# One expert matrix split by rows, the final norm's weights spread on chip, and the output stored in four transfers

## What was changed

The down matrix of the last expert is loaded by three transfers, of partitions 0 to 111, 112 to 119 and 120 to 127, and its wait counts all three. The final norm's weights are fetched as one row of 4 KB into one partition; during experts 10 to 13 four products of a row of ones with 256 of the weights each spread them over 128 partitions in PSUM, and VectorE copies each quarter back over the weights' tile. The output goes out in four transfers of 128 rows and 512 columns: ScalarE issues the two left halves on its own queue, each right after it has made it, and SyncE the two right halves. The waits at the end count both queues. The part that runs only when an expert has more tokens than the kernel provides for gets the same wait (left out here).

```diff
@@ -984,6 +984,7 @@
         s_cst, s_mem, s_id, s_pk = sem("s_cst"), sem("s_ml"), sem("s_id"), sem("s_pk")
         s_x = [sem("s_xl0"), sem("s_xl1")]
         s_first = [sem("s_first0"), sem("s_first1")]
+        s_out0 = sem("s_out0")
         s_lb, s_wr, s_fw, s_out = sem("s_lb"), sem("s_wr"), sem("s_fw"), sem("s_out")
         s_gu = [sem("s_gu0"), sem("s_gu1")]
         s_w = [sem(f"s_w{i}") for i in range(11)]
@@ -1061,7 +1062,7 @@
 
         def expert_landed(m):
             s = RING[m % NR]
-            return s_w[s], 16 * (EARLY[s] + m // NR + 1)
+            return s_w[s], 16 * (EARLY[s] + m // NR + (3 if m == 3 * NE - 1 else 1))
 
         def planes(g):
 
@@ -1598,6 +1599,7 @@
 
             def turn_h(ex, h):
                 w.wait_ge(*at("h", ex, h))
+                w.wait_ge(*ever("fw", ex - 11))
                 if h:
                     w.wait_ge(*at("sil", ex))
                 elif ex:
@@ -1622,6 +1624,12 @@
                 if gathers(ex):
                     w.wait_ge(*at("x", ex // 4 + 1, gathers(ex)[-1][-1]))
                 e.matmul(B7[:, 0:256], four[rows, :], CG[rows, :], start=True, stop=True).then_inc(mark(pe_moe, ("in ct", ex)), 1)
+
+            def norm_weights(c0):
+                w.wait_ge(s_fw, 16)
+                w.wait_ge(*ever("fw", c0 - 1))
+                part = slice(c0 * 256, c0 * 256 + 256)
+                e.matmul(B6[:, 256:512], c("ones")[0:1, :], fw[0:1, part], start=True, stop=True).then_inc(mark(pe_moe, ("in fw", c0)), 1)
 
             scales(0, 0)
             gather_first()
@@ -1657,6 +1665,8 @@
                 if 0 < ex < NE - 2:
                     down(ex, 0)
                     down(ex, 1)
+                if 10 <= ex < 14:
+                    norm_weights(ex - 10)
                 if 0 < ex < NE - 4:
                     turn_c(ex)
             ex = NE - 1
@@ -2172,6 +2182,8 @@
                 w.wait_ge(*at("rstd", "end", t))
                 w.wait_ge(*at("weighed", t))
                 copy(done_[:, t, 0:512], weighed[:, t, :], scale=SS["end"][:, t:t + 1]).then_inc(mark(act_out, ("out", t, 0)), 1)
+                w.wait_ge(*at("out", t, 0))
+                e.dma_start(out[0, t * 128:t * 128 + 128, 0:512], done_[:, t, 0:512]).then_inc(s_out0, 16)
 
             w.wait_ge(*at("flag"))
             over = e.value_load(flagi[0:1, 0:1])
@@ -2880,6 +2892,10 @@
                     w.wait_ge(*at("y", m, 1))
                     w.wait_ge(*ever("combined", m - 1, 1))
                     copy(Ys[:, 512:1024], B5[:, :]).then_inc(mark(dve_moe, ("ys", m, 1)), 1)
+                if 10 <= m < 14:
+                    w.wait_ge(*at("in fw", m - 10))
+                    part = slice((m - 10) * 256, (m - 10) * 256 + 256)
+                    copy(fw[:, part], B6[:, 256:512]).then_inc(mark(dve_moe, ("fw", m - 10)), 1)
                 if m == 0:
                     turned_g(0)
                 turned_c(m)
@@ -2919,7 +2935,7 @@
                 stt(done_[:, t, 512:1024], acc[t][1][:, :], SS["end"][:, t:t + 1], fw[:, 512:1024], ALU.mult, ALU.mult).then_inc(
                     mark(dve_norm, ("out", t, 1)), 1)
 
-            w.wait_ge(s_fw, 16)
+            w.wait_ge(*at("fw", 3))
             weigh(0)
             end_mean(0)
             weigh(1)
@@ -3011,7 +3028,9 @@
                 if m in (0, NR):
                     e.dma_start(slots[RING[0]][:, 2048:4096], rows[:, 2048:4096]).then_inc(s_w[RING[0]], 16)
                     return
-                e.dma_start(slots[RING[m % NR]], rows).then_inc(s_w[RING[m % NR]], 16)
+                parts = (slice(0, 112), slice(112, 120), slice(120, 128)) if m == 3 * NE - 1 else (slice(0, 128),)
+                for part in parts:
+                    e.dma_start(slots[RING[m % NR]][part, :], rows[part, :]).then_inc(s_w[RING[m % NR]], 16)
 
             def first_half_of(m):
 
@@ -3062,17 +3081,17 @@
             for m in range(3, 3 * NE):
                 if m == NR:
                     w.wait_ge(*at("ranks out"))
-                    e.dma_start(fw, A["final_norm_w_2"].partition_broadcast(128)).then_inc(s_fw, 16)
+                    e.dma_start(fw[0:1, :], A["final_norm_w_2"].rearrange("(a n) -> a n", a=1)).then_inc(s_fw, 16)
                 expert(m)
 
             for t in range(2):
-                w.wait_ge(*at("out", t, 0))
                 w.wait_ge(*at("out", t, 1))
-                e.dma_start(out[0, t * 128:t * 128 + 128, :], done_[:, t, :]).then_inc(s_out, 16)
+                e.dma_start(out[0, t * 128:t * 128 + 128, 512:1024], done_[:, t, 512:1024]).then_inc(s_out, 16)
             w.wait_ge(*at("flag"))
             over = e.value_load(flagi[0:1, 0:1])
             with e.If(over > 0):
                 w.wait_ge(s_out, 32)
+                w.wait_ge(s_out0, 32)
                 for ex in range(NE):
                     if ex:
                         w.wait_ge(fp_down, 2 * ex)
```

## The program it belongs to

```python
def run_block(args):                      # one block of one expert's tokens
    toks, wts, e = args
    xb = x_pad[toks]
    hid = jax.nn.silu(xb @ w1[e]) * (xb @ w3[e])
    return (hid @ w2[e]) * wts[:, None].astype(xb.dtype)
...
x = x + hierarchical_moe(...)             # top-1 group, top-2 experts, 64 experts
return rmsnorm(x, final_norm_w)           # y * g, g has 1024 elements
```

## The kernel as it stood

| What | Value |
|---|---|
| median of 3 runs | 1531.18 us (1530.84 to 1533.78) |
| span of the profiled execution | 1530.3 us |
| the three timed runs | 1533.78, 1530.84, 1531.18 us |
| TensorE busy | 1434.5 us, 94% of the span |
| VectorE, ScalarE busy | 646.0 us (42%), 523.6 us (34%) |
| moved by the load queue | 494.14 MB, 79.2% of 16 engines' span |
| load of an expert matrix, issue to landing | 48.3 us (median) |
| store of half the output (512 KB), issue to landing | 3.5 us (median) |
| DMA in equal slices of 2.275 us from 1503.7 us on | 324, 281, 202, 158, 43, 0, 0, 7 GB/s |

### Its profile

The page is one execution under the profiler, slowest core; times in us unless marked ns, Lnnn a source line. Parts: engine busy times, 40 slices in busy tenths (PEclk is TensorE's granted clock), DMA queues, the critical chain, the costliest instruction groups (busy, mean ns, idle before and its releaser), DMA issues.

```text
span 1530.3 us, 21405 instructions
## 1 busy us (share of the span) xinstructions
PE 1434.5 (94%) x8881; PEld 874.4 (57%) x8881; DVE 646.0 (42%) x1536; ACT 523.6 (34%) x1160; POOL 0.2 (0%) x4
## 2 busy tenths in 40 slices
PE   7999999999999999999999999999889898888987
PEld 7787877798988888444444444444334434334332
DVE  5978778769677575322222222221212212122111
ACT  6668767777767653111010111100101000010112
POOL 0000000000000000000000000000000000000000
PEclk9999999999999999999999999999999999999999
DMA  8442643343433969999999999999999999999995
GB/s 285 166 165 85 220 163 141 112 162 133 168 115 107 341 226 380 363 429 427 428 427 427 427 428 425 428 427 427 428 426 427 428 427 427 429 425 429 427 428 219
DMA packets 71974, 495.56 MB, mean 324 GB/s; under 512 B 6304, under 2 KB 10816, under 8 KB 46656
## 3 DMA queue, kind: packets, MB, share of 16 engines
q1 hardware_dynamic: 71872, 494.14, 79.2%
HBM read 493.07 MB, written 1.05 MB: 323 GB/s over the span
## 4 chain that ended last, share of the span: by engine, by line
PE 64%; DMA 29%; DVE 4%; ACT 2%; issue 1%; another core or an unknown queue 0%; SPq 0%; DVEq 0%; ACTq 0%
DMA arena<-in_expert_w 25%; PE ps L1193 24%; PE ps L1567 8%; PE ps L1574 8%; PE ps L1595 5%; PE ps L1606 4%; DMA tenth<-in_expert_w 3%; PE ps L1190 3%; PE ps L1546 2%; DVE arena L2205 1%; PE ps L1171 1%; PE ps L1624 1%; PE ps L1525 1%; DVE w_lo L2205 1%; PE ps L1218 1%; DVE arena L2213 1%
## 5 line engine op out<-in xcount | busy, mean ns | idle before, releaser
L2202 DVE COPY arena<-ps 128x512 f32<-128x512 f32 (+3 forms) x230 | 122.8, 556 | 469.6 <-PE ps L1567 347.0
L1731 ACT ACTIVATE arena<-ps 128x512 f32<-128x512 f32 (+5 forms) x267 | 129.9, 494 | 528.2 <-PE ps L1595 310.3
L1567 PE MATMUL ps<-arena 128*32 128x512 f32 x1864 | 227.7, 605 | 47.0 <-DMA arena<-in_expert_w 46.6
L1574 PE MATMUL ps<-arena 128*128 128x512 f32 x504 | 246.9, 612 | 0.5 <-DVE arena L2202 0.5
L1731 ACT ACTIVATE w_hi<-arena 128x512 fp32r<-128x512 f32 (+4 forms) x348 | 203.6, 607 | 126.2 <-PE ps L1193 109.3
L2205 DVE TENSOR_TENSOR w_lo<-arena,w_hi 128x512 fp32r<-128x512 f32 (+4 forms) x332 | 206.4, 649 | 83.3 <-ACT w_hi L1731 82.8
L1606 PEld LDWEIGHTS ps<-arena 128*128 128x128 f32 x1024 | 129.1, 191 | 85.2 <-issue 82.4
L1193 PE MATMUL ps<-w_hi,hT_hi 128*128 128x512 f32 (+4 forms) x448 | 172.8, 386 | 3.1 <-DVE w_lo L2205 2.2
L1193 PE MATMUL ps<-w_hi,hT_lo 128*128 128x512 f32 (+4 forms) x448 | 166.6, 372 | 0.0
L1193 PE MATMUL ps<-w_lo,hT_hi 128*128 128x512 f32 (+4 forms) x448 | 166.2, 371 | 0.0
L1567 PEld LDWEIGHTS ps<-arena 128*32 128x32 f32 x1864 | 49.4, 110 | 186.1 <-issue 103.0
(11 more groups left out here) (198 smaller groups left out, 1426.9 us busy)
## 6 DMA issues: line engine op xcount, KB each, us to landing
arena<-in_expert_w SPq DMA_DIRECT2D x174, 2048.0 KB, 48.3
arena<-in_w_in SPq DMA_DIRECT2D x24, 2048.0 KB, 7.8
tenth<-in_expert_w SPq DMA_DIRECT2D x16, 2048.0 KB, 49.1
arena<-in_w_out SPq DMA_DIRECT2D x8, 1024.0 KB, 5.9
arena<-in_w_mem_kv SPq DMA_DIRECT2D x2, 2048.0 KB, 10.5
arena<-in_w_branch_hgrn SPq DMA_DIRECT2D x2, 2048.0 KB, 9.5
arena<-in_w_out SPq DMA_DIRECT2D x2, 2048.0 KB, 10.9
arena<-in_w_branch_mla SPq DMA_DIRECT2D x2, 2048.0 KB, 8.0
```

What stands on the lines that cost most here:

```text
L1567: o = e.matmul(B[32 * j:32 * j + 32, :], Xs[:, k, q:q + 32], plane(m, k), start=i == 0, stop=i == 1)
L1574: i = e.matmul(acc[t][h][:, :], CT[ex % 2][:, t * 128:t * 128 + 128], Ys[:, h * 512:h * 512 + 512], start=False, stop=False)
L1731: return e.activation(o, i, ACTF.Copy, scale=scale)
L2202: return e.tensor_copy(o, i)
```

## On the chip

Slower: a run takes 0.63% more time than it did.

The changed kernel takes 1541.94 us (1540.66 to 1543.45, 4 runs) against 1532.38 us (1530.84 to 1533.78, 4 runs) for the kernel before, run beside it: a ratio of 1.0063, 95% interval 1.0051 to 1.0075, so 9.6 us slower. Its profiled execution spans 1540.7 us, 10.4 us more than the 1530.3 us of before.

What follows compares the result with a forecast made beforehand. The prediction took the stream of matrices to set the pace through the experts, then a chain of dependent work; -1.2 us (weights' broadcast) and -0.2 us (output) made -1.4 us, so 1529.8 us, between 1528.0 and 1531.5.

Steps and rivals of the forecast that it cites:

- The step that failed: Last matrix's split: off the path, no cost; its product starts at 1516.93 us after the combining products, without a DMA wait.
- The term of -1.2 us for the weights' broadcast: Weights' fetch: 0.52 MB less at 427 GB/s, so every later matrix and the last up product come 1.2 us earlier.
- the empty stream: Between weights' fetch and first full stretch: stream runs empty, the 1.2 us are lost; with late output 1531.8 us; no own chance.
- the spreading products cost nothing: Four products spreading the weights fall where TensorE has room, 254.8 of 290 us busy; cost nothing.
- The term of -0.2 us for the output: Output at the end: first transfer 0.4 us earlier, last ones half-size, ScalarE's second half up to 0.6 us later; -0.2 in all.

## Afterwards

### Why the prediction was wrong

**The main cause.** The changed kernel took 1541.94 us, 9.6 us more than the kernel before, where 1.4 us less was forecast. The load of the last matrix in slices of 112, 8 and 8 rows makes the kernel slower by itself: put alone into the kernel before it gave a ratio of 1.0053 (1.0036 to 1.0070), and the whole change with only this split taken back gave 0.9998 (0.9988 to 1.0008). Where these slices are under way, other loads that are under way with them slow down too. From 1500 to 1510 us each busy transfer engine of the changed kernel moved 12 to 15 GB/s instead of 26, at a full share of busy time.

**Which property of the split.** With the last matrix in two slices of 64 rows each and nothing else changed the kernel is as slow (1.0049, 1.0032 to 1.0065), so neither the smallness of the 8-row slices nor an uneven load is needed. Three transfers cut by columns, each over 128 partitions, take the time of the kernel before (0.9998, 0.9988 to 1.0007). So do two transfers that read the matrix in HBM by halves and write them to all partitions (0.9998, 0.9988 to 1.0007). What decides is how the transfers cover the partitions that they write. The Trainium skill, page "SBUF — State Buffer", section "Door 1: The DMA port swizzle", states that partitions 0 to 63 reach only 8 of the 16 ports of SBUF, and the page "DMA: Bandwidth & Descriptors", section "The descriptor swizzle", that in a transfer of 128 partitions each engine writes one port. By that rule 64 rows halve the rate, an estimate of 13.2 GB/s for a busy engine from the 26.4 measured; the trace of the two slices of 64 rows comes near it with 15.1 and 13.4 GB/s. For the slices of 112, 8 and 8 rows, which came to between 10.7 and 15.8 GB/s in the two kernels that have them, no such estimate is worked out here, and which of the three slices does the slowing was not tried. No run here records which engine writes which partition, so that engines meet at a port is the reading that fits, and it is not shown directly.

**The step that failed: the split was put off the path and at no cost, because the product with the last matrix starts without a wait.** The row that was read is right, and it holds in the changed kernel too: its last down product starts at 1527.13 us without a wait for its matrix. But the transfer engines do not march together. In the kernel before, their share falls from 0.97 (1500 to 1505 us) to 0.60 and on to 0.25 from 1510 to 1515 us: some are through with everything while others still carry rows of earlier matrices. The trace's records of landings, 16 for a load and so one for each engine, show it: the matrix of the last up product lands on the first engine at 1494.70 us and on the last at 1506.19 us, and the first engine is through with the matrix after that one at 1499.60 us. Where the last matrix was cut by columns, its rows can be told by their size, and the first of them starts at 1499.85 us, 4.7 us before the matrix of the last up product has landed on the last engine (1504.56 us). So the first engines reach the slices of the last matrix while the last ones still load the matrix of the last up product, and the slices slow the latter: in the changed kernel a row of 16 KB takes 1.17 us from 1500 to 1505 us (the median; 0.61 us before), these long rows set in at 1500.00 us, but for two single ones, and that matrix lands on the last engine at 1511.69 us. The product that needs it, whose matrix the change doesn't touch, started 5.51 us later (1511.74 instead of 1506.23 us), after a wait of 5.54 us instead of 1.51. Of these 5.51 us, 1.48 were there ahead of the tail, before the long rows set in, and 4.03 arose from the slowed loads. The prediction asked of the split only when its own data would be ready, not what it does to loads that share the engines and the SBUF with it.

**The second part of the loss is the clock.** In both kernels the granted clock fell to 0.50, the 1.2 GHz level, while TensorE stood idle ahead of the last up product: at 1505.8 us in the kernel before, idle from 1504.72 us, and at 1507.4 us in the kernel after, idle from 1506.20 us. Before, the products went on at 1506.23 us and the clock was back at 1.00 before 1510 us. After, TensorE stood idle until 1511.74 us and then ran products with short waits between them, and the clock came back only at 1524.5 us. So the fall is not new; the split made the stretch at the low level longer. In all three kernels with slices of rows the mean is 0.50 from 1510 to 1520 us, while in the four others the lowest mean of a 5 us window between 1500 and 1520 us is 0.66 to 0.73. The first down product then took 3.64 us instead of 1.92 and the adding products 4.66 instead of 3.70; together with the turning products at 1.92 instead of 1.08 us and a further wait of 0.61 us for a matrix, the product starts fall behind by another 2.03 + 2.66 us up to the last down product. The Trainium skill, page "TensorE: Matmul & The Clock Gate", section "Part 1: The HAM clock gate", gives the idle state as the one at 1.2 GHz; the trace agrees, as both falls came during an idle stretch. Of the 8.72 us that arose in the tail up to the last down product, about half (4.03 + 0.61) is waiting and half is work at the low clock.

**The term of -1.2 us for the weights' broadcast came out at nothing that can be measured.** The prediction took 0.52 MB at 427 GB/s out of a stream that it held to be full, and named the empty stream as its doubt. The doubt was the case. The queue's issues in the kernel before, around that fetch, and last the fetch in the list of DMA issues, with its time to landing:

```profile
591.42 14.89 SPq L3014 DMA_DIRECT2D arena<-in_expert_w  x4
611.38 0.33 SPq L3065 DMA_DIRECT2D arena<-in_final_norm_w  x1
617.27 0.33 SPq L3012 DMA_DIRECT2D tenth<-in_expert_w  x1
...
arena<-in_final_norm_w SPq DMA_DIRECT2D x1, 512.0 KB, 5.8
```

and in the kernel after:

```profile
612.33 0.29 SPq L3084 DMA_DIRECT2D arena<-in_final_norm_w  x1
618.23 0.34 SPq L3029 DMA_DIRECT2D tenth<-in_expert_w  x1
```

The next load is issued 5.89 us after the weights' fetch before and 5.90 us after, because it waits for the first expert's product to free the slot; the broadcast had landed 5.8 us after its issue, inside that gap. From 600 to 620 us the engines' share was 0.86 before and 0.81 after, and from 616 to 620 us 0.47 and 0.28: the broadcast filled a part of a hole. The row that could have told was the stretch around the fetch, not the full stretch 600 us later. That the spreading products cost nothing held as far as it can be measured: with the split alone taken back the kernel took 0.9998 of the time of the kernel before.

**The term of -0.2 us for the output can't be told from nothing.** The prediction counted on an earlier first transfer and smaller last ones. From VectorE's last instruction to the end there were 4.57 us in the changed kernel and 4.49 us with the split taken back. The five kernels that store in two transfers have 4.38 (the kernel before), 4.51, 4.69, 4.75 and 4.98 us, so the difference is smaller than their spread. Transfers of half the size landed in 2.7 and 2.9 us instead of 3.5. Against this, ScalarE's issue of 0.38 us stands between its halves, and its second half started 0.46 us after the first had ended; the timeline names VectorE for that wait, but VectorE's work had ended at 1535.34 us, before the issue was over.

### What to carry to other kernels

Where a load shares the engines with others, cut it by columns, over all 128 partitions, rather than by rows: three transfers cost nothing by columns (0.9998) and about 8 us by rows (1.0053). This was tried on the last matrix of one kernel only. "Its own product doesn't wait for it" does not put a transfer off the path while other loads are in flight; ask also what it does to them. Before bytes are taken out of a stream, look whether the stream is full at the very place where they are fetched.

### What was not expected of the hardware

A load of 2 MB cut into parts of the partitions slows other loads in flight, to between 11 and 16 GB/s for a busy engine instead of 26 in the three kernels that have such a load, and the trace shows it as a busy share near 1 at about half the rate or less, with longer rows. The engines of one queue drift apart: at the end of the kernel before one matrix lands on the first engine 11.5 us before it lands on the last (1494.70 and 1506.19 us), and the busy share falls over about 10 us (0.97, 0.60, 0.25 in windows of 5 us), so the loads of the last three matrices overlap although they were issued in order.
